# A hybrid decoder layer on eight cores: order of the first transfers, weight issue, table load, a bank of its own for a sum, and a last group in two halves

## The chip, the cores and the metric

The kernel runs on the 8 cores of one Trainium2 chip. Each core computes one batch element of a decoder layer; all run the same program on data of their own. The metric is the device time of the slowest core in microseconds (us). TensorE (PE) multiplies, VectorE (DVE) and ScalarE (ACT) work on tiles between, GpSimd (POOL) issues the weight loads and does some tiles, and the sync engine (SP) issues the other transfers.

## What is computed

```python
h   = RMSNorm(x)                                   # x: 2048 tokens x 1024, f32, one batch element per core
q_a, k_a, v_a, q_r, f_r, i_r, g_r = h @ W_in
A   = sliding-window attention (window 128, sinks, partial rotary by positions)
R   = gated linear recurrence in chunks of 64 (HGRN2), 4 heads of 128
x   = x + concat(RMSNorm(A), RMSNorm_head(R) * silu(g_r)) @ W_out
x   = x + CrossAttn(RMSNorm(x), RMSNorm(mem))      # 4 heads, 256 memory tokens
x   = x + SwiGLU(RMSNorm(x))                       # 2816 hidden
y   = RMSNorm_final(x)
```

## The kernel before

Activations stand transposed: channels on the 128 partitions, tokens along the row. The 2048 tokens are four groups (g) of 512, and a group's x is eight tiles `X[g][:, c, :]` of 128 x 512 f32. Every engine has a program of its own, written out by hand in its order; semaphores tie them together. `Buf.take`, `fill` and `back` keep who has a buffer.

**Start.** SP loads the parameters, then the eight tiles of x of group 0 (`in_x00` to `in_x07`) with the positions (`pos_load(0)`) after the second. ScalarE squares each tile as it lands (`square`, L887), TensorE sums the squares with a matrix of ones (`one_sum`, L391), ScalarE makes the reciprocal root as a logarithm and an exponential (`root`, L877 and L880, into NR). DVE turns positions into angles in nine instructions (`tables`, L1243 to L1265), which stand in its order ahead of the normalised activations H (`scaled`, L1216). POOL waits for the sixth tile and then issues weights through slots: seven units of group 0 (k, v, qr, q0 to q3), then sixteen of the recurrence (`hg`: f, q, v, g for four heads). The seven go through a ring of six slots, so q3 takes the slot of k and POOL waits until TensorE is done with k.

**Halves.** The mixing stage is eight halves; half `hi` starts items 2hi and 2hi+1 of the recurrence and finishes items c = 2hi-2 and d = 2hi-1. TensorE's order in half 1 is: f, `hg_T(c)`, f, `hg_U(c)`, `hg_A(c)`, q, `hg_T(d)`, q, `hg_A(d)`, g, `hg_U(d)` (L523), `hg_O(c)`, g, then slots with v, attention scores (`swa_sc`), and `hg_SS(c)`, a slot, `hg_SS(d)` (L566), `swa_av`. Between them lie the sums of squares for the next group (`half_sums`). In halves 0 and 2 the slot between the two hg_SS is empty. On DVE, half 1 interleaves the eight steps of the recurrence state (`hg_rec(c)`, L1322, ending with EB, L1327) with the nine table instructions for the positions of group 1; `hg_U(d)` writes the banks that `hg_rec(c)` reads, so it waits for EB. `hg_SS` sums into PSUM bank 3 and `hg_root` on ScalarE reads it; both items use bank 3. Bank 5 holds every second score tile of `swa_sc`, `hg_A` of even and `hg_O` of even items.

**SP behind the start.** `rope_rows(g)` copies rotated rows of k and q, then SP waits for hg weight q of head 3, loads x of group 1, then the positions of group 1; then it waits for hg weight g of head 3 and loads x of group 2.

**End.** The last third of the feed-forward part is eight output tiles m for each group, seven matmuls each (`down`, `proj_add`, L469), in three banks by turns. DVE adds each to x (`add_x`, L1286), ScalarE squares it (L1196), TensorE sums the group's squares (`fin_sums`, L828) after two tiles of the next group, and DVE scales the group before, two tiles after each of adds 4 to 7 (`scaled`, L1216). Behind the last group stand its root, eight scalings and the stores.

Of the kernel before, what the change touches and what calls it, by code (L numbers as in the profile page):

```python
# [12 lines left out]
DM = 1024  # L13
# [347 lines left out]

def _ffn_order(t):
# [5 lines left out]

FFN_ORDER = [_ffn_order(t) for t in range(3)]
# [3 lines left out]
def pe_program(nc, M, P):  # L373
# [188 lines left out]
    def hg_SS(i):  # L562
        j = i % 2
        pe.wait_ge(*P.kd[j].full(("o2", i)))
        pe.wait_ge(*PS[3].take(("ss", i)))
        pe.matmul(M.PS[3][:, :], lhsT=ONES, rhs=M.KD[j][:, :], start=True, stop=True).then_inc(*T["pe_hg"].tick())  # L566
        PS[3].fill(("ss", i), T["pe_hg"])
# [255 lines left out]
    def fin_sums(g, cs):  # L823
        for c in cs:
            pe.wait_ge(*P.fq[c].full((g, c)))
            if c == 0:
                pe.wait_ge(*PS[3].take(("fin", g)))
            pe.matmul(M.PS[3][:, :], lhsT=ONES, rhs=M.FQ[c][:, :], start=c == 0, stop=c == 7).then_inc(*T["pe_sum"].tick())  # L828
            P.fq[c].back((g, c), T["pe_sum"])
            if c == 7:  # L830
                PS[3].fill(("fin", g), T["pe_sum"])
# [29 lines left out]
    for g in range(NGRP):  # L861
        for m in range(8):
            down(2, m, g, len(THIRDS[2]))
            if g >= 1 and m == 1:
                fin_sums(g - 1, range(8))
            if g == NGRP - 1 and m >= 3:
                fin_sums(g, [m - 3])
    fin_sums(NGRP - 1, range(5, 8))


def act_program(nc, M, P):
# [125 lines left out]
    def hg_root(i):  # L997
        root(("ss", i), 3, P.ro[i % 2], M.RO[i % 2], G, 1.0 / 128)
# [100 lines left out]
    act.activation(out=M.ES[:, :], in_=M.PRM[:, 58:62], func=AF.Exp).then_inc(*T["act_set"].tick("es"))  # L1099
    for c in range(8):  # L1100
# [776 lines left out]
```

## Time and profile before

| | us |
|---|---|
| median of 3 runs | 1027.65 |
| lowest, highest | 1026.62, 1100.91 |
| the profiled execution, device time | 1027.78 |
| its span, slowest core (core 2) | 1026.7 |
| spans of the eight cores | 1019.6 to 1026.7 |
| mean granted TensorE clock of core 2 | 0.976 |
| busy: TensorE, weight load, DVE, ScalarE, POOL | 948.6, 454.7, 478.3, 406.1, 233.3 |

The span is the time from the first to the last instruction of one core in one profiled execution. Rows and views are of the slowest core. Busy time of TensorE near its span means that what stands between its matmuls counts; busy time of the others counts only where TensorE waits for it. A granted clock of 1.00 is 2.4 GHz and 0.50 is 1.2 GHz.

### The profile page before, as it was taken

What the parts mean: (1) busy time and instruction counts of PE and PEld (TensorE: products, weight loads), DVE (VectorE), ACT (ScalarE), POOL (GpSimd) and SP (SyncE); (2) the same over time, 40 slices, a digit from 0 to 9 for tenths busy, and PEclk for the clock granted to TensorE, in tenths of its full rate; (3) what the DMA queues carried; (4) which work ended last, traced back from release to release, by engine and by line L of the source; (5) the groups of instructions that cost most, each with busy time, mean ns of one, the idle gap of its engine ahead of it and who ended that gap; (6) DMA issues with size and microseconds to landing.
All of it is one profiled execution on the core that took longest, in us unless ns stands there. A gap on an engine that the chain in (4) does not pass through costs nothing.

```text
span 1026.7 us, 17089 instructions; the slowest of 8 cores (1019.6 to 1026.7 us)
## 1 busy us (share of the span) xinstructions
PE 948.6 (92%) x5112; PEld 454.7 (44%) x5206; DVE 478.3 (47%) x820; ACT 406.1 (40%) x730; POOL 233.3 (23%) x379
## 2 busy tenths in 40 slices
PE   3975969999999898999999999999999999999994
PEld 0533445446455543444444444444444444444442
DVE  4217577588577565255554312243121243112376
ACT  4563887877777652333245111100111100111342
POOL 1333253453456374331121100000000100000000
PEclk9987989999999999999999999999999999999998
DMA  7991115515654865300054622221122221000035
GB/s 143 155 217 65 29 14 133 98 32 136 120 110 77 155 102 95 52 1 1 1 94 72 103 42 41 41 37 29 29 41 41 44 44 28 0 1 1 1 121 207
DMA packets 38982, 70.69 MB, mean 69 GB/s; under 512 B 3824, under 2 KB 7664, under 8 KB 38896
## 3 DMA queue, kind: packets, MB, share of 16 engines
q0 software_dynamic: 25488, 45.82, 28.4%
q1 hardware_dynamic: 13408, 23.76, 6.9%
q8 instruction: 49, 0.80, 0.3%
q14 instruction: 37, 0.30, 0.1%
HBM read 106.33 MB, written 8.39 MB: 112 GB/s over the span
## 4 chain that ended last, share of the span: by engine, by line
PE 79%; DVE 6%; DMA 5%; issue 5%; ACT 3%; POOL 0%; SPq 0%; DVEq 0%; ACTq 0%; POOLq 0%
PE PS L846 29%; PE PS L469 24%; PE PS L415 13%; DMA T<-pos 3%; PE PS L428 2%; PE PS L391 2%; DMA W<-wu 2%; PE PS L722 1%; DVE H L1216 1%; PE PS L742 1%; DMA X<-xT 1%; DVE X L1216 1%; PE PS L600 1%; PE PS L582 1%; DVE PT L1360 1%
## 5 line engine op out<-in xcount | busy, mean ns | idle before, releaser
L846 PE MATMUL PS<-HTF,W 128*128 128x512 bf16 x1381 | 303.3, 379 | 2.1 <-DVE HTF L1216 0.7
L415 PE MATMUL PS<-H,W 128*128 128x512 bf16 x806 | 201.7, 390 | 16.4 <-DVE H L1216 12.7
L846 PEld LDWEIGHTS PS<-HTF,W 128*128 128x128 bf16 x1408 | 137.7, 98 | 167.2 <-issue 1.4
L1185 ACT ACTIVATE GS<-PS 128x512 f32<-128x512 f32 x88 | 52.6, 598 | 345.5 <-PE PS L846 345.4
L1576 POOL DMA_DIRECT2D W<-wu x176 | 94.3, 552 | 407.8 <-PE PS L846 177.6
L1550 DVE TENSOR_TENSOR HID<-PS,GS 128x512 bf16<-128x512 f32 x88 | 60.9, 692 | 232.7 <-PE PS L846 232.2
L469 PE MATMUL PS<-HID,W 128*128 128x512 bf16 x691 | 152.9, 379 | 0.7
L1286 DVE TENSOR_TENSOR X<-PS,X 128x512 f32<-128x512 f32 x128 | 88.1, 690 | 93.9 <-PE PS L469 93.1
L415 PEld LDWEIGHTS PS<-H,W 128*128 128x128 bf16 x832 | 79.7, 99 | 114.5 <-issue 34.0
L469 PEld LDWEIGHTS PS<-HID,W 128*128 128x128 bf16 x704 | 68.9, 98 | 83.1
L1598 POOL TENSOR_SCALAR SGB<-ST,LG 128x128 bf16<-128x128 f32 x112 | 46.8, 418 | 111.2 <-DVE ST L1322 100.1
L469 PE MATMUL PS<-XO,W 128*128 128x512 bf16 x250 | 59.0, 379 | 0.3
L1657 POOL TENSOR_TENSOR NQ<-X 128x512 bf16<-128x512 f32 x40 | 41.2, 1067 | 64.0 <-PE PS L391 46.3
L1216 DVE SCALAR_TENSOR_TENSOR H<-X,PRM,NR 128x512 bf16<-128x512 f32 x64 | 49.0, 816 | 4.2 <-ACT NR L880 4.1
L1360 DVE TENSOR_TENSOR PT<-E,CB 128x512 bf16<-128x512 bf16 x62 | 39.5, 660 | 14.6 <-ACT E L1004 9.3
L391 PE MATMUL PS<-NQ,CB 128*128 128x512 bf16 (+1 forms) x100 | 29.3, 387 | 17.3 <-DMA CB<-cst 9.1
L428 PE MATMUL PS<-W,H 128*128 128x128 bf16 x640 | 43.7, 234 | 0.0
L428 PEld LDWEIGHTS PS<-W,H 128*128 128x128 bf16 x640 | 41.6, 106 | 3.4 <-issue 1.7
L469 PEld LDWEIGHTS PS<-XO,W 128*128 128x128 bf16 x256 | 25.1, 98 | 30.2
L887 ACT ACTIVATE NQ<-X 128x512 bf16<-128x512 f32 x56 | 32.3, 621 | 14.2 <-DMA X<-xT 11.5
L1004 ACT ACTIVATE E<-PS 128x512 bf16<-128x512 f32 x62 | 34.2, 596 | 9.2 <-DVE PT L1360 5.6
L1322 DVE SCALAR_TENSOR_TENSOR ST<-ST,LG,PS 128x128 f32<-128x128 f32 x96 | 33.1, 344 | 7.6 <-POOL SGB L1598 3.1
(126 smaller groups left out, 929.2 us busy)
## 6 DMA issues: line engine op xcount, KB each, us to landing
W<-wu POOLq DMA_DIRECT2D x160, 256.0 KB, 6.5
X<-xT SPq DMA_DIRECT2D x10, 1024.0 KB, 10.7
yT<-X SPq DMA_DIRECT2D x6, 1024.0 KB, 4.2
W<-wu POOLq DMA_DIRECT2D x16, 224.0 KB, 3.4
X<-xT SPq DMA_DIRECT2D x8, 256.0 KB, 9.0
yT<-X SPq DMA_DIRECT2D x4, 512.0 KB, 4.0
T<-pos SPq DMA_DIRECT2D x4, 256.0 KB, 6.7
MEMX<-memT SPq DMA_DIRECT2D x1, 1024.0 KB, 5.8
```

The source lines that it names most:

```text
L391: pe.matmul(M.PS[3][:, 0:ncol], lhsT=ONES, rhs=M.NQ[b][:, 0:ncol], start=c == 0, stop=c == 7).then_inc(*T["pe_sum"].tick())
L415: mm = pe.matmul(M.PS[pb][:, :], lhsT=w[:, c * 128:(c + 1) * 128], rhs=h[:, c, :], start=c == 0, stop=c == 7)
L428: mm = pe.matmul(M.PS[pb][:, tt * 128:(tt + 1) * 128], lhsT=h[:, c, tt * 128:(tt + 1) * 128], rhs=w[:, c * 128:(c + 1) * 128], start=c == ...
L469: mm = pe.matmul(M.PS[pb][:, :], lhsT=w[:, c * 128:(c + 1) * 128], rhs=src(c), start=c == 0, stop=c == nk - 1)
L846: mm = pe.matmul(M.PS[pb][:, :], lhsT=w[:, c * 128:(c + 1) * 128], rhs=M.HTF[g][:, c, :], start=c == 0, stop=c == 7)
L1185: act.activation(out=M.GS[pair % 2][:, :], in_=M.PS[pa][:, :], func=AF.Silu).then_inc(*T["act_gate"].tick())
L1216: dve.scalar_tensor_tensor(out=dst[:, c, 0:ncol], in0=src[:, c, 0:ncol], scalar=M.PRM[:, col:col + 1], in1=M.NR[:, 0:ncol], op0=ALU.mult, ...
L1286: dve.tensor_tensor(out=M.X[g][:, m, :], in0=M.PS[pb][:, :], in1=M.X[g][:, m, :], op=ALU.add).then_inc(*T["dve_x"].tick(key))
L1360: dve.tensor_tensor(out=M.PT[idx][:, :].rearrange("p (a b) -> p a b", a=4), in0=M.E[idx % 2][:, :].rearrange("p (a b) -> p a b", a=4), in1 ...
L1550: dve.tensor_tensor(out=M.HID[:, jj, g * G:(g + 1) * G], in0=M.PS[pa + 1][:, :], in1=M.GS[pair % 2][:, :], op=ALU.mult).then_inc(*T["dve_m ...
L1576: pool.dma_start(out=M.W[:, s, 0:n], in_=M.wu[unit_of(key), :, 0:n]).then_inc(*T["w%d" % s].tick())
L1598: pool.tensor_scalar(out=M.SGB[j][:, c, :], in0=M.ST[c % 4][:, :], scalar1=M.LG[j][:, c * 64 + 63:c * 64 + 64], scalar2=1.0, op0=ALU.mult, ...
```

## The change

Five edits.

1. SP issues the positions of group 0 behind all eight x tiles, and those of group 1 right behind the rope rows of group 0. The load of x of group 1 waits for hg weight q of head 1 in place of head 3 and stands behind the positions.
2. POOL starts weights after the fourth x tile (`in_x03`) in place of the sixth. q3 of group 0 leaves the ring and goes to slot 15, which hg weight g of head 3 takes later; that weight, the last of the 23, now waits for q3.
3. ScalarE gets one logarithm on one column, ahead of the first squares.
4. `hg_SS` and `hg_root` of odd items use PSUM bank 5.
5. The last third's output stage runs over five pieces, `FIN`: three whole groups and two halves of 256 tokens of group 3. Product, add, square, sum, root, scaling and store of a half have 256 columns. Stores of the halves are two tiles each, 256 KB.

```diff
 def _ring():
-    lst = [(x, 0) for x in QKV]
+    lst = [(x, 0) for x in QKV[0:6]]
 ...
+    if key == ("q3", 0):
+        return slot_of(("hg", "g", 3))
 ...
+def hg_sbank(i):
+
+    return 3 + 2 * (i % 2)
 ...
+FIN = [(0, 0, G), (1, 0, G), (2, 0, G), (3, 0, G // 2), (3, G // 2, G // 2)]
 ...
     def hg_SS(i):
-        j = i % 2
+        j, sb = i % 2, hg_sbank(i)
         pe.wait_ge(*P.kd[j].full(("o2", i)))
-        pe.wait_ge(*PS[3].take(("ss", i)))
+        pe.wait_ge(*PS[sb].take(("ss", i)))
 ...
+    def fin_down(p, m):
+        g, t0, n = FIN[p]
+        wkey, key = ("ffn", FFN_BASE[2] + 2 * len(THIRDS[2]) + m), ("fin", p, m)
+        w = weight(wkey)
+        pb = P.dense(key)
+        for c in range(len(THIRDS[2])):
+            if m == 0:
+                pe.wait_ge(*T["dve_mix"].at(("hid", 2, c, g)))
+            if c == 0:
+                pe.wait_ge(*PS[pb].take(key))
+            mm = pe.matmul(M.PS[pb][:, 0:n], lhsT=w[:, c * 128:(c + 1) * 128], rhs=M.HID[:, c, g * G + t0:g * G + t0 + n], start=c == 0, stop=c == len(THIRDS[2]) - 1)
 ...
-    for g in range(NGRP):
+    last = len(FIN) - 1
+    for p in range(len(FIN)):
         for m in range(8):
-            down(2, m, g, len(THIRDS[2]))
-            if g >= 1 and m == 1:
-                fin_sums(g - 1, range(8))
-            if g == NGRP - 1 and m >= 3:
-                fin_sums(g, [m - 3])
-    fin_sums(NGRP - 1, range(5, 8))
+            fin_down(p, m)
+            if p >= 1 and m == 1:
+                fin_sums(p - 1, range(8))
+            if p == last and m >= 3:
+                fin_sums(p, [m - 3])
+    fin_sums(last, range(5, 8))
 ...
     def hg_root(i):
-        root(("ss", i), 3, P.ro[i % 2], M.RO[i % 2], G, 1.0 / 128)
+        root(("ss", i), hg_sbank(i), P.ro[i % 2], M.RO[i % 2], G, 1.0 / 128)
 ...
+    act.activation(out=M.NR[:, 0:1], in_=M.PRM[:, 0:1], func=AF.Ln, scale=0.0, bias=1.0).then_inc(*T["act_set"].tick())
     for c in range(8):
         square("n1", 0, c, 4, M.X[0][:, c, :], x_ready(0, c))
 ...
+    for p in range(len(FIN)):
+        fin_squares(p, range(2))
+        if p > 0:
+            fin_root(p - 1)
+        fin_squares(p, range(2, 8))
+    fin_root(len(FIN) - 1)
 ...
+    for p in range(len(FIN)):
         for m in range(8):
-            add_x(("hid", 2, m, g), g, m)
-            if g >= 1 and m >= 4:
-                scaled("fin", g - 1, ALL[2 * m - 8:2 * m - 6], M.X[g - 1], M.X[g - 1])
-    scaled("fin", NGRP - 1, ALL, M.X[NGRP - 1], M.X[NGRP - 1])
+            fin_add(p, m)
+            if p >= 1 and m >= 4:
+                fin_scaled(p - 1, ALL[2 * m - 8:2 * m - 6])
+    fin_scaled(len(FIN) - 1, ALL)
 ...
-    pool.wait_ge(*T["in_x05"].at(0))
+    pool.wait_ge(*T["in_x03"].at(0))
 ...
         sp.dma_start(out=M.X[0][:, c, :], in_=M.xT[c * 128:(c + 1) * 128, 0:G]).then_inc(*T["in_x0%d" % c].tick(0))
-        if c == 1:
-            pos_load(0)
+    pos_load(0)
     rope_rows(0)
-    sp.wait_ge(*P.w[slot_of(("hg", "q", 3))].full(("hg", "q", 3)))
+    pos_load(1)
+    sp.wait_ge(*P.w[slot_of(("hg", "q", 1))].full(("hg", "q", 1)))
     for k in range(2):
         x_load("1", 1, 1, k)
-    pos_load(1)
 ...
-    for g in range(NGRP):
-        n = 4 if g < NGRP - 1 else 2
+    for p, (g, t0, nt) in enumerate(FIN):
+        n = 4 if nt == G else 2
```

## Rows read from the trace of the kernel before

**Rows 1.** Page, busy tenths of TensorE in 40 slices of 25.7 us.
```profile
PE   3975969999999898999999999999999999999994
```

**Rows 2.** Waits of the whole run: engine, line, waited for; us in total, times, longest.
```profile
DVE T L1243 <- DMA T<-pos: 14.9, 2, 8.8
```

**Rows 3.** Chain that ended last, 0 to 135 us: start us, us, what.
```profile
32.14 18.41 DMA W<-wu
...
51.71 26.06 DMA T<-pos
```

**Rows 4.** Timeline, 50 to 90 us: start us, us, instruction, idle before and its releaser.
```profile
50.61 1.05 SPq L1676 DMA_DIRECT2D X<-xT  x2
...
65.24 1.15 ACT L887 ACTIVATE NQ<-X 128x512 bf16<-128x512 f32 x2 [3.24 <-DMA X<-xT]
...
77.86 0.43 DVE L1243 CAST T<-T 128x512 f32<-128x512 int32 x1 [8.76 <-DMA T<-pos]
...
82.69 0.15 DVE L1327 COPY EB<-LG 128x1 f32<-128x1 f32 x1
...
83.02 0.61 PE L523 MATMUL PS<-VR,KD 64*128 64x128 bf16 x8 [6.73 <-DVE EB L1327]
...
84.52 3.09 PE L415 MATMUL PS<-H,W 128*128 128x512 bf16 x8
...
87.76 0.60 ACT L953 ACTIVATE SG<-PS 128x512 f32<-128x512 f32 x1 [9.53 <-PE PS L415]
```

**Rows 5.** Windows: us, busy per engine (instructions), granted clock, DMA share, GB/s.
```profile
28.00:30.00 2.00, 1.95 (x20) 1.65 (x20) 0.21 (x1) 0.44 (x1) 2.00 (x4) 1.00 0.26 47
84.00:87.00 3.00, 3.00 (x15) 1.26 (x13) 2.17 (x8) 0.00 (x0) 2.02 (x6) 0.50 0.02 5
```

**Rows 6.** Timeline, 0 to 30 us: the start.
```profile
11.11 0.43 DVE L1243 CAST T<-T 128x512 f32<-128x512 int32 x1 [6.11 <-DMA T<-pos]
...
13.47 3.21 ACT L887 ACTIVATE NQ<-X 128x512 bf16<-128x512 f32 x5 [1.04 <-DMA X<-xT]
...
15.27 3.19 POOL L1576 DMA_DIRECT2D W<-wu  x6 [13.03 <-DMA X<-xT]
15.49 0.69 DVE L1265 TENSOR_TENSOR COS<-T,COS 128x512 f32<-128x512 f32 x1
...
17.55 1.28 ACT L877 ACT_TABLE_LOAD   x1 [0.86 <-PE PS L391]
...
20.27 5.39 DVE L1216 SCALAR_TENSOR_TENSOR H<-X,PRM,NR 128x512 bf16<-128x512 f32 x8 [4.09 <-ACT NR L880]
...
26.93 9.00 POOL L1576 DMA_DIRECT2D W<-wu  x17 [8.48 <-PE PS L415]
```

**Rows 7.** Timeline, near 116 us: the odd hg_SS of half 1.
```profile
116.00 0.38 PE L566 MATMUL PS<-KD,CB 128*128 128x512 bf16 x1 [0.34 <-ACT RO L877]
```

**Rows 8.** Chain, 345 to 352 us: matmuls of 256 columns.
```profile
346.93 1.75 PE PS L684 x16
```

**Rows 9.** Groups by shape, 256 columns: line, instruction, count, busy, mean ns, idle before.
```profile
L1216 DVE SCALAR_TENSOR_TENSOR MN<-MEMX,PRM,NR 128x256 bf16<-128x256 f32 x8 | 3.5, 475 | 0.0
...
L887 ACT ACTIVATE NQ<-MEMX 128x256 bf16<-128x256 f32 x8 | 3.0, 410 | 0.0
```

**Rows 10.** Timeline, 1000 to 1023 us: the last group.
```profile
1000.16 0.63 ACT L1196 ACTIVATE FQ<-X 128x512 bf16<-128x512 f32 x1 [1.29 <-DVE X L1286]
...
1011.43 0.69 DVE L1286 TENSOR_TENSOR X<-PS,X 128x512 f32<-128x512 f32 x1
...
1013.36 0.69 DVE L1286 TENSOR_TENSOR X<-PS,X 128x512 f32<-128x512 f32 x1
...
1016.91 5.39 DVE L1216 SCALAR_TENSOR_TENSOR X<-X,PRM,NR 128x512 f32<-128x512 f32 x8 [1.55 <-ACT NR L880]
```

**Rows 11.** Page, DMA issues: KB each, median us from issue to landing.
```profile
yT<-X SPq DMA_DIRECT2D x6, 1024.0 KB, 4.2
...
yT<-X SPq DMA_DIRECT2D x4, 512.0 KB, 4.0
```

More of the change, by code:

```diff
@@ L821, in down, with fin_sums @@
             done(wkey)
-    def fin_sums(g, cs):
+    def fin_down(p, m):
[9 more added lines that the diff above has]
+            mm = pe.matmul(M.PS[pb][:, 0:n], lhsT=w[:, c * 128:(c + 1) * 128], rhs=M.HID[:, c, g * G + t0:g * G + t0 + n], start=c == 0, stop=c == len(THIRDS[2]) - 1)
+        mm.then_inc(*T["pe_proj"].tick(key))
+        PS[pb].fill(key, T["pe_proj"])
+        if p == len(FIN) - 1:
+            done(wkey)
+    def fin_sums(p, cs):
+        n = FIN[p][2]
         for c in cs:
-            pe.wait_ge(*P.fq[c].full((g, c)))
+            pe.wait_ge(*P.fq[c].full((p, c)))
             if c == 0:
-                pe.wait_ge(*PS[3].take(("fin", g)))
-            pe.matmul(M.PS[3][:, :], lhsT=ONES, rhs=M.FQ[c][:, :], start=c == 0, stop=c == 7).then_inc(*T["pe_sum"].tick())
-            P.fq[c].back((g, c), T["pe_sum"])
+                pe.wait_ge(*PS[3].take(("fin", p)))
+            pe.matmul(M.PS[3][:, 0:n], lhsT=ONES, rhs=M.FQ[c][:, 0:n], start=c == 0, stop=c == 7).then_inc(*T["pe_sum"].tick())
+            P.fq[c].back((p, c), T["pe_sum"])
             if c == 7:
-                PS[3].fill(("fin", g), T["pe_sum"])
+                PS[3].fill(("fin", p), T["pe_sum"])
     pair = 0
@@ L1560, in dve_program, with fin_add, fin_scaled @@
                     add_x(("hid", t, m, g), g, m)
-    for g in range(NGRP):
+    def fin_add(p, m):
+        g, t0, n = FIN[p]
+        key = ("fin", p, m)
+        pb = P.bank[key]
+        dve.wait_ge(*PS[pb].full(key))
+        x = M.X[g][:, m, t0:t0 + n]
+        dve.tensor_tensor(out=x, in0=M.PS[pb][:, 0:n], in1=x, op=ALU.add).then_inc(*T["dve_x"].tick(key))
+        PS[pb].back(key, T["dve_x"])
+    def fin_scaled(p, cs):
+        g, t0, n = FIN[p]
+        if cs[0] == 0:
+            dve.wait_ge(*P.nr.full(("fin", p)))
+        for c in cs:
+            x = M.X[g][:, c, t0:t0 + n]
+            dve.scalar_tensor_tensor(out=x, in0=x, scalar=M.PRM[:, GCOL["fin"] + c:GCOL["fin"] + c + 1], in1=M.NR[:, 0:n],
+                                     op0=ALU.mult, op1=ALU.mult).then_inc(*T["dve_h"].tick(("fin", c, p)))
+        if cs[-1] == 7:
+            P.nr.back(("fin", p), T["dve_h"])
+    for p in range(len(FIN)):
         for m in range(8):
-            add_x(("hid", 2, m, g), g, m)
-            if g >= 1 and m >= 4:
-                scaled("fin", g - 1, ALL[2 * m - 8:2 * m - 6], M.X[g - 1], M.X[g - 1])
-    scaled("fin", NGRP - 1, ALL, M.X[NGRP - 1], M.X[NGRP - 1])
+            fin_add(p, m)
+            if p >= 1 and m >= 4:
+                fin_scaled(p - 1, ALL[2 * m - 8:2 * m - 6])
+    fin_scaled(len(FIN) - 1, ALL)
 def pool_program(nc, M, P):
@@ L1718, in sp_program @@
     x_load("3", 3, 3, 1)
-    for g in range(NGRP):
-        n = 4 if g < NGRP - 1 else 2
+    for p, (g, t0, nt) in enumerate(FIN):
+        n = 4 if nt == G else 2
         for k in range(0, 8, n):
-            sp.wait_ge(*T["dve_h"].at(("fin", k + n - 1, g)))
-            sp.dma_start(out=M.yv[:, k:k + n, g * G:(g + 1) * G], in_=M.X[g][:, k:k + n, :]).then_inc(*T["out_y"].tick("all"))
+            sp.wait_ge(*T["dve_h"].at(("fin", k + n - 1, p)))
+            sp.dma_start(out=M.yv[:, k:k + n, g * G + t0:g * G + t0 + nt], in_=M.X[g][:, k:k + n, t0:t0 + nt]).then_inc(*T["out_y"].tick("all"))
     sp.wait_ge(*T["out_y"].at("all"))
```

22 lines of the change are left out of this document (10 added, 12 removed).

## The prediction

> **What bounds the kernel now.** I read the page first. TensorE is busy 9 tenths or more in most slices [rows 1], so work off that engine counts only where TensorE stands still. The reader is to look for the slices that are not 9: the first, the third and fourth, a few behind them, and the last. The change touches exactly the first four slices, some single waits up to slice 15, and the end; from 545 to 960 us TensorE runs without a gap and nothing there is touched.
>
> The waits come next: the vector engine (DVE) stood 14.9 us in two pieces for the positions, 8.8 of it at once [rows 2], and that is no engine's own work. The chain of waits says why: a weight issued at 32.14 landed 18.41 us later; only then did the SP queue issue the next x and, behind it, the positions, which took 26.06 us to land [rows 3]. The timeline shows what hung on them. The squares of the second group began only at 65.24, when x landed (issued at 50.61); the first table operation on the positions ran at 77.86, although the state update ahead of it was long done; EB followed at 82.69 and hg_U (L523) at 83.02, for which TensorE had stood 6.73 us; the hg projection after it took 3.09 us where eight matmuls elsewhere take 1.73; the silu that reads it came at 87.76 [rows 4]. In that stretch the granted clock was 0.50, the lower level, 1.2 GHz, right after TensorE had stood for almost 7 us [rows 5].
>
> **The change, part by part.**
>
> *Positions ahead of the next x.* The wait removed is for a transfer, so I ask what the stretch does when x and positions are there. After the change the positions of group 1 go out when the rope rows of group 0 are issued, at about 39.4, and x for group 1 right behind, since the weight they wait for is the 11th of 23. Weights: before, eleven of them moved between 30 and 50.55, 1.86 us each; the DMA share of 0.26 from 28 to 30 shows the hole in front of them, while POOL stood until 26.93 for a ring place [rows 5, 6]. With no held place 22 weights go out in one go and only hg g3 waits, for q3 at about 38. If the stream starts at 15 it has moved 13.1 at 39.4, and 9.9 are left. Before, x (1 MB) landed 14.6 us after its issue beside this stream (50.61 to 65.24), 72 KB per us. At that rate positions (0.26 MB) land near 43 and the first x half near 58, the second at 60 to 73. ScalarE asks for the first at 62 and for the second at about 71.5. So the transfers are off the path. The tightest weight is not near either: hg q2 is the 16th and lands at about 45 to 50, needed at 66.
>
> The Trainium skill (DMA: Bandwidth & Descriptors, "Queues, rings and completion order") says that each DMA engine takes turns between the queues packet by packet. By that rule an early x could halve the weights' rate to 3.7 us each; the 20th would land near 65 instead of 53, its use is at 76, and the sum stays as it is.
>
> Now the stretch itself, from before's own durations. hg_T and f3 end at 65.3; with x there, hg_U and hg_A of the even item run to 66.2, then 1.7 for q2, 0.5 for sums, 0.2, 1.8 for q3, 0.3, 1.8 for g: TensorE is at hg_U of the odd item at 73.2. DVE starts its mask at 66.5, needs 0.7 + 0.35, and then the 5.0 us that it took from 77.86 to 82.84: EB at 72.6. So hg_U comes at 73.2 instead of 83.02, 9.8 us earlier. Then hg_O and g at full clock: g ends at 76.05 where it ended at 87.6, 1.3 us more by the clock and 0.3 by the shorter way into it. ScalarE is free at 75.7, so the silu of L953 moves from 87.76 to 76.2: **−11.5 us**. What follows it (sine, table load, logarithm, norm, the next H) hangs on that silu and moves along. Bounds: 6.7 (TensorE's own wait alone) and 12.5 (the clock stays up in the next low stretch too).
>
> *Head.* The positions of group 0 move behind all eight x tiles. Before, c3 landed at 13.4 and the rest near 15; the nine transfers together are the same bytes, so the last of them, now the positions, lands near 15. The x tiles come one place earlier: the squares end about 0.64 earlier, and the table load of 1.28 ahead of the logarithm is gone, so NR is there near 18.3 instead of 20.2. But DVE works in order: the table chain, which took from 11.11 to 16.18, stands in front of H. It now runs from 15.0 to 20.1, and H starts at about 20.2 where it started at 20.27 [rows 6]. The early table load (1.28, now in ScalarE's wait for x) is hidden behind DVE's own chain: **0**. What is late next is the positions. Bounds: −1 (they land at 14) and +1 (at 16); without the tables in front it would be −1.9.
>
> *Bank.* The odd hg_SS no longer waits for the logarithm of the even one. At 116.00 it had stood 0.34 us for it [rows 7]; there are four such places in halves 1, 2, 3 and 5 (three at 0.3, one near 0.5 with the exponential of bank 5 the next to end). Afterwards swa_av follows, whose masks are ready. **−1.3**, bounds 0 and −2.
>
> *Last group in halves.* Matmuls of 256 columns: 16 take 1.75 us, 0.11 each, so 112 cost 12.3 where 56 long ones cost 12.1 [rows 8]. Short forms save less than half: scaling 0.475 where a long one alone takes 0.75, the square 0.41 against 0.64 [rows 6, 9]. In the chain of DVE a long scaling takes 0.66 (eight in 5.39), and a step of an add and two scalings was 1.93 (1011.43 to 1013.36), so a long add takes 0.60 [rows 10]. With halves a short add is 0.33, a short scaling 0.39. Half one still carries the long scaling of group 2. Its last square was at 1000.16; two short tiles stand ahead of its sums instead of two long ones, so these end at 1001.15, and behind two short squares, logarithm and exponential (0.60 + 0.63) its NR is there at 1004.05. Then a step is 0.33 + 1.32 = 1.65, while TensorE makes a tile in 0.76. Four steps end at 1010.4; TensorE stands about 2.4 us for banks meanwhile. Half two: the sums of half one wait for its last square and end near 1010, three more tiles with a sum between follow, TensorE gives the fifth at 1012.8, then four steps of 0.33 + 0.78 end at 1017.3, the last add at 1016.55, against 1014.05 before. From last add to first scaling was 2.86; square, logarithm and exponential are 0.2 shorter each, 2.2. Eight scalings take 3.2 for 5.4: 1018.75 to 1021.95, against 1022.30. So the halves give only 0.35 on DVE, because the same 16 additional instructions slow the steps ahead. The last store is half the bytes: 1024 KB took 4.2 and 512 KB 4.0 [rows 11], so the size counts little by itself, but the short ones queue less behind each other at the end; I take 0.5 between 0.1 and 1. Together **−0.85**. Bounds: −4 (DVE never sets the pace) and +4 (below).
>
> Sum against the profiled execution: 1026.7 − 11.5 + 0 − 1.3 − 0.85 = 1013.05 span; 1.1 us lie around it (1027.78 against 1026.7), so 1014.1, given as 1014. That execution is 0.13 above the median, 1027.65. The other cores spread over 7 us, and the slow ones are those that wait longest for positions, so the slowest gains in full.
>
> **Rivals.**
> - *The clock falls in the last group.* TensorE stands 0.9 and 1.5 us between short tiles. For it: the 3.09 us after the long stand [rows 4, 5]. Against: these stands are short and TensorE is busy two thirds. If the clock falls at 1010, the six last tiles take 1.5 us instead of 0.75 each: +5, so 1019. The Trainium skill (TensorE: Matmul & The Clock Gate, "A second HAM failure mode: psum-queue depth-cycling") says that small idles between groups of matmuls that cycle through PSUM banks can bring the low clock; that is this case, and rows 5 show only the fall after a long stand.
> - *Only the visible wait goes.* Something else, such as ScalarE's order of work, holds hg_U soon after, and the change gives 6.7 and half of the rest: 1027.8 − 6.7 − 0.6 = 1020.5.
> - *More comes loose*: clock up in the next stretches and DVE not the pace at the end: 1007 and below.
> - *The head collides; slower.* POOL now starts after c3. If its weights move while c4 to c7 and the positions (1.3 MB) still do, these go at the 72 KB per us of above: 18 us from 12.5, positions at 30.5, H at 35.7 instead of 20.27, +15.4, time 1029. It turns the result slower once positions land past about 29. Against it: x is through by 15, and a weight issued at 12.3 needs its own way first. A short overlap would cost 1 to 5 us.
>
> **How the numbers follow.** Forecast 56%, clock 16%, visible wait only 13%, more 8%, head collision 7% (slower than before 3 of them). Range 1007.5 to 1021: it takes in the forecast and the two rivals up to 1020.5 and leaves out the rest. About 2% is what a measurement of this kernel can tell from no change, 20.6 us: below 1007.1 is 6%, above 1048 is 1%, the rest 93% within.
>
> **What would show it.** Right: no wait of DVE for positions in half 1, hg_U of the odd item near 73, the following g at full clock; H of group 0 at about 20 with DVE idle before the tables, not after; no wait of the odd hg_SS for RO; last scaling at about the same distance from the start of the last group as before. Wrong: squares at 62 still waiting for x; the first positions later than 16; granted clock under 1 after the start of the last group; DVE idle in it.

## The result and the profile after

The changed kernel takes 1018.4 us (median), the kernel before 1027.5 beside it: ratio 0.9901, 95% interval [0.9888, 0.9914]. Forecast were 1014.0 us, 13.65 less; measured are 9.1 less. The profiled execution has a span of 1017.3 us on its slowest core, core 7; before it was core 2 with 1026.7. (In some executions of any kernel one die runs slower throughout; the ratios, and every median and mean span in the tables below, leave these out, and without them the two medians above are 1017.7 and 1027.3.)

The page after, TensorE's busy tenths, against [rows 1]: the third slice went from 7 to 8, the fourth from 5 to 7, the sixth from 6 to 7, the fourteenth from 8 to 9 and the last from 4 to 6; the first fell from 3 to 2.

```profile
PE   2987979999999998999999999999999999999996
```

To see where the time went I cut every core's execution at four points that both traces have: the start of the first scaling into H of group 0, the same of group 1, the start of the first product into HID (the feed-forward part, FFN), and the end of the last scaling. The five stretches, us:

| stretch | mean of 8 cores, before | after | core 2 before | core 7 after | forecast |
|---|---|---|---|---|---|
| start to first H (head) | 19.70 | 20.95 | 20.27 | 22.35 | 0 |
| to first H of group 1 (half 1) | 72.61 | 63.44 | 74.93 | 64.20 | −11.5 |
| to first HID (halves 2 and on) | 458.14 | 459.01 | 458.02 | 459.13 | −1.3 |
| to the end of the last scaling | 469.08 | 469.32 | 469.08 | 469.31 | −0.35 |
| to the end of the span | 3.60 | 2.43 | 4.40 | 2.31 | −0.5 |
| span | 1023.12 | 1015.14 | 1026.7 | 1017.3 | −13.65 |

Core 2 against core 7, column by column: +2.1, −10.7, +1.1, +0.2, −2.1. So half 1 gave nearly what was forecast; what is missing is 2.1 us in the head and 2.4 (+1.1 for −1.3) between group 1's first H and the FFN.

**Half 1, core 7 after.** Timeline, 40 to 88 us, against [rows 4]:

```profile
42.48 0.56 SPq L1732 DMA_DIRECT2D T<-pos  x1
...
64.38 1.13 ACT L914 ACTIVATE NQ<-X 128x512 bf16<-128x512 f32 x2
...
70.07 0.42 DVE L1275 CAST T<-T 128x512 f32<-128x512 int32 x1
...
74.88 0.15 DVE L1359 COPY EB<-LG 128x1 f32<-128x1 f32 x1
...
75.73 0.40 PE L532 MATMUL PS<-VR,KD 64*128 64x128 bf16 x8
...
77.08 1.89 PE L424 MATMUL PS<-H,W 128*128 128x512 bf16 x8 [0.18 <-issue]
...
79.11 0.60 ACT L980 ACTIVATE SG<-PS 128x512 f32<-128x512 f32 x1 [1.01 <-PE PS L424]
```

(`SPq` is the issue of a transfer on SP's queue.) Neither the squares nor the cast of the positions waits for a transfer; hg_U of the odd item (now L532) waits for nothing, and the hg projection behind it runs its eight matmuls in 1.89 us at full clock where they took 3.09. Less the 2.08 us that this core's head is later, EB is at 72.8 (forecast 72.6), hg_U at 73.65 (73.2), the silu at 77.03 (76.2).

**Head, core 7 after.** Timeline, 0 to 30 us, against [rows 6]:

```profile
1.52 5.82 SPq L1745 DMA_DIRECT2D X<-xT  x8
7.38 0.48 SPq L1732 DMA_DIRECT2D T<-pos  x1
...
4.93 1.28 ACT L1127 ACT_TABLE_LOAD   x1
...
11.33 11.89 POOL L1629 DMA_DIRECT2D W<-wu  x22 [9.10 <-DMA X<-xT]
...
15.18 1.26 ACT L914 ACTIVATE NQ<-X 128x512 bf16<-128x512 f32 x2 [2.44 <-DMA X<-xT]
...
17.24 0.43 DVE L1275 CAST T<-T 128x512 f32<-128x512 int32 x1 [12.07 <-DMA T<-pos]
18.00 0.63 ACT L907 ACTIVATE NR<-NR 128x512 f32<-128x512 f32 x1
21.61 0.69 DVE L1297 TENSOR_TENSOR COS<-T,COS 128x512 f32<-128x512 f32 x1
22.35 5.39 DVE L1248 SCALAR_TENSOR_TENSOR H<-X,PRM,NR 128x512 bf16<-128x512 f32 x8
```

NR is there at 18.63. The scaling into H starts at 22.35, without idle time before it: DVE had been making the tables since 17.24, and it works in order. The positions came at 17.24, not at 15.

**Tail, core 7 after.** DVE's timeline, 1000 to 1015 us, against [rows 10]:

```profile
999.50 0.42 DVE L1600 TENSOR_TENSOR X<-PS,X 128x256 f32<-128x256 f32 x1
...
1001.15 0.42 DVE L1600 TENSOR_TENSOR X<-PS,X 128x256 f32<-128x256 f32 x1
...
1005.81 0.42 DVE L1600 TENSOR_TENSOR X<-PS,X 128x256 f32<-128x256 f32 x1 [0.97 <-PE PS L842]
...
1008.06 0.42 DVE L1600 TENSOR_TENSOR X<-PS,X 128x256 f32<-128x256 f32 x1
...
1009.18 0.43 DVE L1600 TENSOR_TENSOR X<-PS,X 128x256 f32<-128x256 f32 x1
...
1011.73 3.26 DVE L1609 SCALAR_TENSOR_TENSOR X<-X,PRM,NR 128x256 f32<-128x256 f32 x8 [1.33 <-ACT NR L907]
```

A step of the first half of the tokens takes 1.65 us (999.50 to 1001.15), one of the second 1.12 (1008.06 to 1009.18): the forecast had 1.65 and 1.11. The last scaling ends at 1014.99 and the span 2.3 later. The page's DMA issues, against [rows 11]:

```profile
yT<-X SPq DMA_DIRECT2D x8, 256.0 KB, 2.3
```

### The profile page after: what moved, and what is told of

Read it like the earlier page. It is cut to its first block, busy times and chain, and to the rows that moved or that the text cites. A ratio compares the mean times of both kernels' runs of the same rounds, so it can differ in the third digit from the quotient of the medians.

```text
span 1017.3 us, 17406 instructions; the slowest of 8 cores (1013.4 to 1017.3 us)
## 1 busy us (share of the span) xinstructions
PE 958.3 (94%) x5270; PEld 461.1 (45%) x5270; DVE 481.0 (47%) x836; ACT 407.1 (40%) x741; POOL 233.0 (23%) x379
## 4 chain that ended last, share of the span: by engine, by line
PE 86%; DVE 6%; issue 4%; ACT 3%; DMA 1%; SPq 1%; POOL 0%; DVEq 0%; ACTq 0%; POOLq 0%
PE PS L872 30%; PE PS L478 20%; PE PS L424 16%; PE PS L842 4%; PE PS L437 4%; PE PS L400 2%; PE PS L731 1%; PE PS L751 1%; DVE H L1248 1%; PE PS L609 1%; DMA T<-pos 1%; DVE X L1609 1%; DVE PT L1392 1%; PE PS L591 1%; PE PS L617 1%
## 5 line engine op out<-in xcount | busy, mean ns | idle before, releaser
L424 PE MATMUL PS<-H,W 128*128 128x512 bf16 x832 | 206.8, 391 | 15.5 <-DVE H L1248 13.9
L1582 DVE TENSOR_TENSOR HID<-PS,GS 128x512 bf16<-128x512 f32 x88 | 60.9, 692 | 232.7 <-PE PS L872 232.2
L478 PE MATMUL PS<-HID,W 128*128 128x512 bf16 x480 | 103.9, 379 | 0.0
L1318 DVE TENSOR_TENSOR X<-PS,X 128x512 f32<-128x512 f32 x96 | 66.2, 690 | 74.5 <-PE PS L478 74.5
L478 PEld LDWEIGHTS PS<-HID,W 128*128 128x128 bf16 x480 | 47.0, 98 | 56.6
L842 PE MATMUL PS<-HID,W 128*128 128x512 bf16 (+1 forms) x280 | 50.3, 336 | 0.7 <-DVE X L1600 0.6
L437 PEld LDWEIGHTS PS<-W,H 128*128 128x128 bf16 x640 | 42.5, 108 | 3.4 <-issue 1.7
L400 PE MATMUL PS<-NQ,CB 128*128 128x512 bf16 (+1 forms) x104 | 29.9, 387 | 14.7 <-DMA CB<-cst 8.9
L842 PEld LDWEIGHTS PS<-HID,W 128*128 128x128 bf16 x280 | 27.0, 98 | 23.0 <-issue 1.3
(131 smaller groups left out, 1025.4 us busy)
## 6 DMA issues: line engine op xcount, KB each, us to landing
X<-xT SPq DMA_DIRECT2D x10, 1024.0 KB, 10.6
```

The costliest lines, as they stand in the source:

```text
L400: pe.matmul(M.PS[3][:, 0:ncol], lhsT=ONES, rhs=M.NQ[b][:, 0:ncol], start=c == 0, stop=c == 7).then_inc(*T["pe_sum"].tick())
L424: mm = pe.matmul(M.PS[pb][:, :], lhsT=w[:, c * 128:(c + 1) * 128], rhs=h[:, c, :], start=c == 0, stop=c == 7)
L437: mm = pe.matmul(M.PS[pb][:, tt * 128:(tt + 1) * 128], lhsT=h[:, c, tt * 128:(tt + 1) * 128], rhs=w[:, c * 128:(c + 1) * 128], start=c == ...
L478: mm = pe.matmul(M.PS[pb][:, :], lhsT=w[:, c * 128:(c + 1) * 128], rhs=src(c), start=c == 0, stop=c == nk - 1)
L842: mm = pe.matmul(M.PS[pb][:, 0:n], lhsT=w[:, c * 128:(c + 1) * 128], rhs=M.HID[:, c, g * G + t0:g * G + t0 + n], start=c == 0, stop=c == l ...
L1318: dve.tensor_tensor(out=M.X[g][:, m, :], in0=M.PS[pb][:, :], in1=M.X[g][:, m, :], op=ALU.add).then_inc(*T["dve_x"].tick(key))
```

## The experiments

All start from the kernel after, and line numbers are those of its trace. Ratios are to the kernel before, in the same session. The slowest of eight cores scatters by 1 to 3 us from run to run, so next to the median I give the mean span, over the eight cores and all comparable executions. The kernel after, measured in two sessions, has 1014.3 and 1014.1. The mean span scatters too: between single executions of one kernel it differs by 0.5 to 3.4 us. e1 to e4, e5 to e8 and e9 to e12 were three sessions on three chips, in which the kernel before had mean spans of 1023.2, 1025.4 and 1023.8; of the experiments' sessions the kernel after stood in the last alone, as e12. So a difference of about 1 us in a mean span is weak by itself, across sessions above all, and the stages carry the argument.

**What freed half 1?** Two parts of the change could have: SP's new order, and the weight stream without a held place. `e2_sp1_old` takes the first back, `e6_ring_old` the second, `e9_both_old` both.

```diff
 e2, e9:
-    pos_load(1)
-    sp.wait_ge(*P.w[slot_of(("hg", "q", 1))].full(("hg", "q", 1)))
+    sp.wait_ge(*P.w[slot_of(("hg", "q", 3))].full(("hg", "q", 3)))
     for k in range(2):
         x_load("1", 1, 1, k)
+    pos_load(1)
 e6, e9:
-    lst = [(x, 0) for x in QKV[0:6]]
+    lst = [(x, 0) for x in QKV]
-    if key == ("q3", 0):
-        return slot_of(("hg", "g", 3))
```

> The changed kernel with SP's order behind the start undone: x of group 1 waits for hg weight q of head 3 again and the positions of group 1 go out behind x. The weight issue without a held place stays. Theory A (the place of the positions and x in SP's queue is what paid): DVE waits for the positions in half 1 again, 4 to 8 us, hg_U of the odd item comes at 78 to 81 instead of 72 to 75.7, time 1023 to 1027. Theory B (the earlier weight stream paid, since it cleared the DMA engines): the positions land before 70 anyway and the time is within 1.5 us of 1018.4.

> The kernel after, with the held ring place for q3 put back: POOL stops before its 23rd weight... as in the kernel before, while the earlier start (after the fourth x tile) and SP's new order stay. Theory A (either edit of the pair is enough; with SP's new order the x of group 1 waits only for hg q1, which is the 11th weight): positions at about 43 to 45, no stall of the vector engine in half 1, the stage from the first scaling of group 0 to that of group 1 stays at 63.4 +- 1, time 1018.4 +- 1.5. Theory B (the hole in the weight stream is what makes everything behind it late, whatever SP's order): the hole comes back ahead of 30 us, hg q1 lands after 48, x after 62, and the stage grows by 5 us or more, time 1023 or above. The run also tells whether the stretches at the lower clock between group 1's first scaling and the FFN, which are longer after the change than before (31 us of them a core against 24), follow the shifted ring: with the old ring they would be near 24 and that stage 0.8 us shorter.

> The kernel after, with both parts that could free half 1 undone together: the held ring place for q3 is back and SP issues x of group 1 behind hg q3 and the positions behind x, as before. Each of them undone alone left the half-1 stage (first scaling of group 0 to that of group 1) at 62.6 to 62.7 us, mean over the cores. Theory A (the two are interchangeable: one of them is enough, and only both together make x and positions late): the stall returns in full, the vector engine waits for positions of group 1 at about 77, the stage is 72 to 73 us and the time 1018.4 + 9 = 1027, within 2 of the kernel before. Theory B (something else in the change removed the stall, such as the earlier start of the weights after the fourth x tile): the stage stays near 63, time 1018.

| kernel | median us | ratio [95%] | half-1 stage, mean (range) | mean span |
|---|---|---|---|---|
| after | 1017.7 | 0.9901 [0.9888, 0.9914] | 63.44 (61.6 to 64.4) | 1014.3 |
| e2_sp1_old | 1017.6 | 0.9898 [0.9883, 0.9912] | 62.70 (60.7 to 64.4) | 1014.3 |
| e6_ring_old | 1017.7 | 0.9885 [0.9870, 0.9900] | 62.57 (60.9 to 64.3) | 1014.2 |
| e9_both_old | 1028.9 | 1.0031 [1.0003, 1.0058] | 72.73 (70.3 to 75.4) | 1024.4 |

The same kernel again (e12_after_again, below) has 62.32 in this stage, so differences of 1 us between the first three rows mean nothing; the 9 to 10 us of the last row do.

DVE's waits for positions in the whole run: us in total, times, longest; e2_sp1_old (core 6), e6_ring_old (core 6), then e9_both_old (core 2), a fence each:

```profile
DVE T L1275 <- DMA T<-pos: 10.4, 1, 10.4
```

```profile
DVE T L1273 <- DMA T<-pos: 12.0, 1, 12.0
```

```profile
DVE T L1273 <- DMA T<-pos: 21.5, 2, 11.9
```

Once is the head's; a second time comes only with both taken back, as its timeline has it:

```profile
80.25 0.43 DVE L1273 CAST T<-T 128x512 f32<-128x512 int32 x1 [9.69 <-DMA T<-pos]
```

In that kernel SP issues x of group 1 at 52.24 (core 2); in e2 at 43.98 although it waits for q3 again, since q3 is among the weights that went out early; in e6 the positions go at 41.99 and x at 43.03 although the stream has its hole again, since q1 has landed by then. So either part alone is worth the whole 9 to 10 us and the other nothing on top. Theory B of e2 (the stream, not the order) was half the truth; theory A of e6 and of e9 was the whole.

The last row has a second lesson. e9_both_old keeps every other part of the change, and in the profiled execution its mean span is 1023.14, against 1023.12 for the kernel before: head +1.2, everything behind DVE's last scaling −1.3, the rest within 0.4. (The 1024.4 of the table takes in three executions of nine in which two cores took some 10 us more than the others; the other six have 1023.3.) So what the change brings on balance is half 1: the head takes back what the end gives, and what the bank gives goes to a lower clock, as shown below.

**The head.** Four runs. `e1_pos_early` puts the positions of group 0 behind the second x tile again; `e5_pool_x05` starts the weights after the sixth x tile again; `e10_pos_early_x05` does both; `e7_no_ln` leaves the early logarithm out; `e8_pos_early_no_ln` is e1 without it.

```diff
 e1, e8, e10:
-    pos_load(0)
+        if c == 1:
+            pos_load(0)
 e5, e10:
-    pool.wait_ge(*T["in_x03"].at(0))
+    pool.wait_ge(*T["in_x05"].at(0))
 e7, e8:
-    act.activation(out=M.NR[:, 0:1], in_=M.PRM[:, 0:1], func=AF.Ln, scale=0.0, bias=1.0)
```

> The changed kernel with one edit: the positions of group 0 go out behind the second x tile again; everything else stays. Theory A (DVE's table chain behind the late positions is what sets the first H): positions land near 10 as before the change, the tables are done near 15, H waits for NR alone. NR has no table load in front any more, so H starts at 18 to 19.5 on the cores where the changed kernel had 19.9 to 22.4; the whole run is 1.5 to 3 us shorter than the changed kernel's 1018.4. Theory B (the early weight traffic is what delays the start, whatever is last in the queue): the last x tiles land as late as the positions did, 15 to 17, the squares and NR move back with them, H starts at 20 to 22 and the time stays within 0.7 us of 1018.4.

> The kernel after, with POOL starting its weights after the sixth x tile again instead of the fourth. Theory A: the first positions land late (mean over the cores 15.8) partly because the weights issued from about 12 share the DMA engines with the last x tiles and with them. Then they land near 15 here, the first scaling into H starts at about 20.2 instead of 20.95 (mean over the cores), and the mean span falls by 0.7 us; the median goes to about 1017.7. Theory B: a weight's own way to its first byte covers the two x tiles, and the positions are late by their place behind 2 MB of x alone: positions stay within 0.3 us of 15.8, and nothing moves by more than 0.3 us. A later weight start could also cost: the odd half-1 items do not wait for weights in the kernel after, so I expect 0 from that side.

> Positions of group 0 behind the second x tile (as in e1_pos_early, where the first scaling came at 18.90, mean over the cores) and the weights after the sixth x tile (as in e5_pool_x05, which moved it by -0.5). Theory A (the x tiles themselves are slowed by weights that move beside the last of them, and the squares' end sets the head once the positions are early): the first scaling at about 18.4, mean span 0.5 below e1_pos_early, median 1015. Theory B (a weight's own way covers the two tiles): same as e1_pos_early within 0.3 us.

> The kernel after without the early logarithm, so that ScalarE loads its table between the last square and the root of the first norm. Both theories of the head agree here: in the kernel after the first scaling into H waits for the tables that the vector engine makes from the positions (NR is ready at 18.6 on core 7, the scaling starts at 22.35), so the load of 1.28 us is hidden and the early load is worth nothing: head and time within 0.3 us of 20.95 and 1018.4. If it is worth something here, the squares' end and not the positions set the head: +1.3.

> Positions of group 0 behind the second x tile again, and no early logarithm: the head of the kernel before with the rest of the change. Against e1_pos_early (positions early, logarithm early), where H waited for ACT's NR and started at 18.90 (mean over the cores), the table load of 1.28 us now lies between the sums and the root: H at 20.2, time 1.3 us above that run's 1015.4, so about 1016.6 and still 1.7 below the kernel after. If the early load bought nothing there either, H stays at 18.9.

| kernel | median us | ratio [95%] | positions used | first H | mean span |
|---|---|---|---|---|---|
| after | 1017.7 | 0.9901 [0.9888, 0.9914] | 15.80 | 20.95 | 1014.3 |
| e1_pos_early | 1015.4 | 0.9871 [0.9855, 0.9886] | 10.23 | 18.90 | 1011.2 |
| e5_pool_x05 | 1016.7 | 0.9877 [0.9862, 0.9892] | 15.29 | 20.43 | 1013.4 |
| e10_pos_early_x05 | 1015.4 | 0.9872 [0.9857, 0.9887] | 10.39 | 19.21 | 1011.0 |
| e7_no_ln | 1017.1 | 0.9880 [0.9864, 0.9895] | 15.43 | 20.59 | 1012.7 |
| e8_pos_early_no_ln | 1017.0 | 0.9875 [0.9856, 0.9894] | 10.19 | 20.54 | 1012.1 |

"Positions used" is the start of the first cast of them, mean over the cores as the next column.

e1_pos_early, DVE's timeline on core 0, 14 to 20 us:

```profile
15.20 0.69 DVE L1297 TENSOR_TENSOR COS<-T,COS 128x512 f32<-128x512 f32 x1
18.77 1.42 DVE L1248 SCALAR_TENSOR_TENSOR H<-X,PRM,NR 128x512 bf16<-128x512 f32 x2 [2.88 <-ACT NR L907]
```

With the positions early the table chain is done at 15.9, DVE stands 2.88 us for NR, and H starts 2 us sooner on the mean core. The mean span falls by 3.1; what goes beyond the 2 lies in half 1 (0.7 us in the profiled execution), where the same kernel scatters by as much. So theory A of that run holds: the late positions, with the tables in front of H, are the loss in the head. e8 puts ScalarE's table load back in front of NR, here on core 6, 16 to 20 us:

```profile
16.74 1.28 ACT L904 ACT_TABLE_LOAD   x1 [0.87 <-PE PS L400]
18.04 0.60 ACT L904 ACTIVATE NR<-PS 128x512 f32<-128x512 f32 x1
18.73 0.63 ACT L907 ACTIVATE NR<-NR 128x512 f32<-128x512 f32 x1
```

and H moves from 18.90 to 20.54, the 1.28 of the load and 0.36 more, which the run does not explain. So the early load pays 1.3 us at the head with the positions early, and nothing with them late (e7: 20.59). That e7 is a little faster than the kernel after all the same, against what was expected of it, has another cause, further down. The two parts of the change stood against each other: the one made ScalarE's chain shorter, the other made DVE's chain the longer one.

The weights' start is a small matter: e5 has its positions and H 0.5 us sooner on the mean core, as the sharing theory wanted; its mean span is 0.8 lower, which is within the scatter. e10 against e1 shows no gain (mean span 0.2 lower, H 0.3 later), which is the other theory's outcome. The windows of core 7 after show the weights beside the other transfers (columns as in [rows 5]):

```profile
10.00:12.00 2.00, 1.47 (x3) 0.26 (x3) 0.00 (x0) 1.52 (x3) 0.67 (x2) 1.00 1.02 300
12.00:14.00 2.00, 1.39 (x3) 0.21 (x2) 0.00 (x0) 0.74 (x2) 2.00 (x5) 1.00 0.96 208
14.00:16.00 2.00, 0.05 (x1) 0.08 (x1) 0.00 (x0) 0.82 (x2) 2.00 (x4) 1.00 0.96 128
16.00:18.00 2.00, 1.11 (x2) 0.13 (x2) 0.66 (x2) 1.03 (x2) 2.00 (x5) 1.00 1.13 160
```

The DMA engines are busy throughout, and from 12 on they move 128 to 208 GB/s. Before (core 2), the x tiles and positions moved at 319 between 10 and 12 with no weights beside them, and from 14 on 31 GB/s were left:

```profile
10.00:12.00 2.00, 0.59 (x1) 0.10 (x1) 0.78 (x2) 0.20 (x1) 0.00 (x0) 1.00 1.01 319
14.00:16.00 2.00, 1.60 (x3) 0.31 (x3) 1.69 (x4) 1.93 (x4) 0.73 (x2) 1.00 0.08 31
```

The Trainium skill (DMA: Bandwidth & Descriptors, "Queues, rings and completion order") says that a DMA engine takes turns between its queues packet by packet. By that rule the last x tiles and the positions lose time to each weight issued from 11.3 on. The trace agrees as far as it goes: the rate fell from 300 to 208 and 128 GB/s, and the positions came at 17.24 on this core. In e5 the weights still start before the positions have landed (at 13.89 on its core 7, the positions used at 15.31), so no run has the positions last and the weights clear of them, and how much of the delay is theirs beyond the 0.5 us stays open.

**The bank.** `e3_bank_old` gives the odd hg_SS the shared bank again.

```diff
-    return 3 + 2 * (i % 2)
+    return 3
```

> The changed kernel with hg_SS and hg_root of the odd items on bank 3 again. Theory A (the prediction's term): four waits of the odd hg_SS for RO come back, 0.3 to 0.5 each, and the time is about 1.3 us longer, 1019.7. Theory B (the wait was passed on, since what follows the odd hg_SS is paced by ScalarE and the masks, and the stretch from the second H to the feed-forward part got no shorter with the change): RO waits come back in the list of waits, that stretch stays within 0.4 us of the changed kernel's, and the time stays within 0.5 us of 1018.4.

1018.7 us, ratio 0.9910 [0.9894, 0.9927]; mean span 1015.4, 1.1 to 1.3 above the kernel after; the stage from group 1's first H to HID 459.88 against 459.01. So the edit is worth about 1 us net. hg_SS stood in all 6.7 us for ScalarE before (first fence) and 6.7 in e3 (second; us in total, times, longest):

```profile
PE PS L566 <- ACT RO L877: 5.1, 4, 4.1
PE PS L566 <- ACT RA L877: 1.6, 6, 0.3
```

```profile
PE PS L575 <- ACT RA L904: 4.1, 7, 2.1
PE PS L575 <- ACT RO L904: 2.6, 4, 1.6
```

In the kernel after it is 5.2, none of it for RO:

```profile
PE PS L575 <- ACT RA L904: 4.1, 7, 2.1
PE PS L575 <- ACT E L1031: 1.1, 1, 1.1
```

**Why that stage is longer than before all the same.** It has the bank's gain and yet went from 458.14 to 459.01. The granted clock explains it. (Below, times at 1.2 GHz are read from the clock records of the traces. The expectations of e11 and e12 say 7.2 us for what these give as 6.8: twice what the rounded mean over 40 us lacks.) The windows of core 7 after, 396 to 412 us (313 to 325 us behind its group 1's first H; before, the same work on core 2 lies at 409 to 421):

```profile
400.00:404.00 4.00, 2.75 (x8) 0.85 (x8) 2.19 (x4) 0.66 (x2) 0.00 (x0) 0.62 1.10 191
404.00:408.00 4.00, 4.00 (x11) 1.42 (x10) 0.00 (x0) 1.12 (x2) 0.00 (x0) 0.53 0.61 113
408.00:412.00 4.00, 4.00 (x20) 1.85 (x19) 1.61 (x3) 1.23 (x2) 0.53 (x1) 1.00 0.14 12
```

and of core 2 before:

```profile
409.00:413.00 4.00, 2.83 (x8) 0.99 (x8) 1.71 (x3) 1.21 (x3) 0.00 (x0) 0.78 1.12 209
413.00:417.00 4.00, 4.00 (x16) 1.67 (x15) 0.69 (x1) 0.57 (x1) 0.00 (x0) 0.79 0.40 74
```

In both TensorE was busy 2.8 of 4 us, then fully, and the granted clock fell to 1.2 GHz. Where it is either 1 or 0.5, the time at the lower level is twice what the mean lacks: 1.8 + 1.7 us before and 3.0 + 3.8 after. Between 300 and 340 us behind that first H it is 3.4 us on all eight cores before and 6.8 on all eight after. In the 20 us behind it there are 6.8 to 10.2 us before and 10.2 on all cores after; between cores of one kernel that differ in it alone (e5: core 2 with 6.8, 456.90; core 6 with 10.2, 458.83) this costs 1.9 us.

Over the whole stage the mean core has 25.2 us at 1.2 GHz before and 30.7 after. Take half of a core's time at 1.2 GHz off its stage, and what is left is 442.8 to 444.0 us on all 96 cores of the twelve kernels with the new bank, and 445.0 to 446.3 on all 16 with the old one (before and e3). So the clock costs the stage about half the time spent at the lower level, some 2.8 us more after than before, and at equal clock the bank is worth about 2.1 us; e3, which differs from the kernel after in the bank alone, has 445.8 on the mean core against 443.6. hg_SS's own waits account for 1.5 of that; where the rest arises is not traced. The held ring place has no part in it: e6, for which 24 us at 1.2 GHz were thought possible, has 29.9.

The kernel e7_no_ln, whose stage is 457.17 instead of 459.01, gave the hint: without the early logarithm the 6.8 us are gone on six of eight cores. On core 6 the same place reads

```profile
398.00:402.00 4.00, 2.09 (x8) 0.84 (x9) 2.90 (x5) 0.49 (x1) 0.00 (x0) 1.00 1.12 206
402.00:406.00 4.00, 4.00 (x20) 1.76 (x19) 0.83 (x2) 1.10 (x3) 0.00 (x0) 1.00 0.74 137
```

The same eight matmuls, the same distance behind group 1's first H, and here the clock did not fall. It fell 75 us earlier instead, for 3.4 us, on the five cores of e7 that have none in this place; core 6:

```profile
324.00:328.00 4.00, 4.00 (x15) 1.24 (x12) 3.68 (x9) 2.92 (x9) 1.07 (x3) 0.61 1.09 142
```

So e7 has 27.3 us at 1.2 GHz in the stage on all eight cores, where the kernel after has 30.7 on all eight. `e11_exp_for_ln` puts a one-column exponential in the logarithm's place, and `e12_after_again` is the kernel after once more.

```diff
-    act.activation(out=M.NR[:, 0:1], in_=M.PRM[:, 0:1], func=AF.Ln, scale=0.0, bias=1.0)
+    act.activation(out=M.NR[:, 0:1], in_=M.PRM[:, 0:1], func=AF.Exp, scale=0.0, bias=0.0)
```

> The kernel after with an exponential of one column in the place of the early logarithm: the same instruction count and the same signal, but no table is loaded early. Taking the early logarithm out left the head alone and shortened the stage from group 1's first scaling to the FFN from 459.0 to 457.2 us, since other stretches ran at the lower clock. Theory A (the early table load itself, by what it shifts, decides which stretches fall): as without the logarithm, the stage is 457.2 and the 7.2 us at the lower clock between 300 and 340 us behind group 1's first scaling are gone on most cores; time 1017. Theory B (it is the additional instruction, not the load): the stage is 459.0 with the 7.2 us on all cores, time 1018.4.

> The kernel after, unchanged, as the measure of how far single results and the mean over the cores repeat: median 1018.4 within 1, mean span 1014.3 within 0.7; the 7.2 us at the lower clock between 300 and 340 us behind group 1's first scaling on all eight cores if they belong to the program, on some of them if they are chance.

e11: 1017.7 us, ratio 0.9898 [0.9883, 0.9912]; stage 458.85, 6.8 us on all eight cores. e12: 1017.7 us, 0.9897 [0.9880, 0.9913]; stage 458.56, 6.8 us on all eight. So it is not chance and not the table load; nor is it the chip, since e5 and e6, from the same chip and session as e7 and e8, have the 6.8 us on all cores. Of the kernels with the new bank, the ten that have one more ScalarE instruction at the start show 6.8 us on all 80 cores, the two without it (e7, e8) on 4 of 16; with the old bank (before, e3) it is 3.4 on all 16, with or without it. How one short instruction 400 us earlier does that stays open: nothing in the traces between shows it. What is shown is the price: on cores alike in the first 20 us, e7 and e8 with 3.4 us have 457.0 to 457.4 (four cores) and the kernel after with 6.8 has 458.8 to 459.2, 1.7 us more; within e8 alone, core 3 with 6.8 us has 459.06 against 456.96 to 457.38.

**The last group.** `e4_fin_whole` finishes it in one piece again.

```diff
-FIN = [(0, 0, G), (1, 0, G), (2, 0, G), (3, 0, G // 2), (3, G // 2, G // 2)]
+FIN = [(0, 0, G), (1, 0, G), (2, 0, G), (3, 0, G)]
-        n = 4 if nt == G else 2
+        n = 4 if p < len(FIN) - 1 else 2
```

> The changed kernel with the last group whole again (four pieces of 512 tokens, the last group's stores two tiles each, 512 KB). Theory A (halves give 0 to 0.5 us on DVE and about 1 in the last store): 1 us longer than the changed kernel, near 1019.4; from the first product of the feed-forward part to DVE's last scaling 469.1 us against 469.3, from there to the end of the span 3 to 4.4 against 2.3 to 2.8. Theory B (the halves lose more on DVE's pace than they give): the time is equal or up to 1 us shorter, 1017.4 to 1018.4.

1018.6 us, ratio 0.9904 [0.9889, 0.9919], mean span 1015.4, 1.1 to 1.3 above the kernel after with single executions from 1013.1 to 1016.5, so the whole run hardly shows the halves. The stages do: DVE's end comes 469.08 behind the first HID in one piece and 469.32 in halves, so the halves lose 0.24 there; behind DVE's end 4.36 us remain in one piece and 2.43 in halves, −1.93. Together the halves are worth 1.7 us. In e4_fin_whole (core 4) the last scaling looks as in [rows 10]:

```profile
1008.15 5.39 DVE L1609 SCALAR_TENSOR_TENSOR X<-X,PRM,NR 128x512 f32<-128x512 f32 x8 [1.55 <-ACT NR L907]
```

Eight scalings take 5.39 us there and 3.26 in halves, but the sixteen more short instructions ahead of them took the difference back.

## Why the prediction was right, and where it was not

The total was inside the range (1007.5 to 1021) and nearest to the rival at 1019 by number, but that rival's mechanism did not occur. Half 1, which is most of the forecast, came by the mechanism named. None of the other terms came at its size, and that they cancel in part is luck.

- **Half 1, −11.5: held.** Core 2 alone gained 11.50 (74.93 to 63.43), core 7 10.57. The mean core gained 9.2, since it waited less before. The silu, 2.08 us of head taken off, came at 77.03 for a forecast of 76.2. (The durations that the step lists from 66.2 add up to 72.5, not 73.2; EB at 72.6, which it names as well, leads to about the same place.) The step put it down to SP's order and the weight stream together; the runs show that each suffices by itself. The positions went out at 42.5 instead of 39.4, behind the last rope rows, and still nothing was late.
- **Head, 0: failed, +1.25 on the mean core and +2.1 between the slowest ones.** The step that failed is "the nine transfers together are the same bytes, so the last of them, now the positions, lands near 15". They are the same bytes, but no longer alone: weights moved beside them from about 12. On the mean core the positions were used at 15.80; starting the weights later (e5) gives 0.5 us of that back, and the rest is not isolated. The working had even the rule for what follows, a table chain of 5.1 us in front of H, and it held: 17.24 + 5.11 = 22.35. The mean core loses 0.4 more because the term was read on core 2, where H began at 20.27 before, not at the mean of 19.70. One of the text's own signs of being wrong came with it: first positions later than 16, on cores 1, 5 and 7. The rival of the collision had the right mechanism at a small size; it allowed 1 to 5 us for "a short overlap", and what e5 shows of it is 0.5. Positions used between 14.65 and 17.24 by core also made the head choose the slowest core, which the text took from half 1 alone.
- **Bank, −1.3: the waits went as forecast (6.7 to 5.2 us in all), the time did not.** e3 has the four waits for RO again, 2.6 us instead of 1.3; in the kernel after 1.1 us for an exponential stand in their place. By e3 the net is −0.9, at equal clock −2.1, and against the kernel before the stage grew by 0.9. The step that failed is the clock taken as given there: it was weighed only in the low stretch next to the stall and in the last group, and that other stretches might change by 2.8 us was no term.
- **Tail, −0.85: −0.9 for the mean core, by two errors.** DVE +0.24 instead of −0.35. The steps themselves and the last scalings came as forecast. What failed is "TensorE gives the fifth at 1012.8", 459.6 behind the first HID: it came at 460.1 (1005.81, with DVE standing 0.97 us for it), and everything behind it by as much later. What follows DVE's end −1.17 (e4: −1.93) instead of −0.5: a 256 KB store took 2.3 us where 512 KB took 4.0 (4.2 in e4) and 1024 KB 4.2, so size does count here.
- **The rival "clock falls in the last group": did not happen.** TensorE stood 0.65 and 0.85 us between the last sums, and the window of core 7 after from 1005 to 1010 has the clock at 1.00; it fell at 1011.9, behind TensorE's last matmul (1010.31):

```profile
1005.00:1010.00 5.00, 3.81 (x34) 3.03 (x31) 4.19 (x12) 2.02 (x6) 0.00 (x0) 1.00 0.65 234
```

The Trainium skill (TensorE: Matmul & The Clock Gate, "A second HAM failure mode: psum-queue depth-cycling") tells of small idles between groups of matmuls that bring the lower clock. For the last group the trace does not bear it out; near 400 us the clock did fall in this kernel, and in e7 the same matmuls with the same idles ran without a fall.

- **"Only the visible wait goes" and "more comes loose"** did not occur: half 1 gained 9.2 us on the mean core and 10.6 and 11.5 on cores 7 and 2, not 6.7, and behind it nothing more came loose, since the clock was lower there for longer.

## What to carry to other kernels

Before moving a transfer "to the end of the same bytes", ask what else starts to move in that time, and which engine's in-order chain hangs on the one moved: here it cost 2 us in front of a gain of 9, and e1_pos_early, with the old place, is the best version found, level with e10_pos_early_x05 (1015.4 us, 0.9871 [0.9855, 0.9886]). Where two edits aim at one stall, undo each alone and both together: here either suffices. And where the measure is the slowest of eight cores, read stage by stage on all of them, and take the time at the lower clock off first: the bank's 2.1 us and the halves' 1.7 were visible there and hardly in the median.

## What the runs showed of the hardware

- At one place of this program the stretch at 1.2 GHz is the same on every core: 6.8 us on 80 of 80 cores, 3.4 on all 16 with the old bank, 0 or 3.4 on 12 of 16 where one ScalarE instruction at the start is missing. One such difference is 1.7 to 1.9 us, as much as the halves brought.
- In this stage, where TensorE sets the pace, a microsecond at 1.2 GHz costs about half a microsecond: stages from 455.6 to 459.3 us become 442.8 to 444.0 on 96 cores once half their time at that level is taken off.
- A DMA share near 1 does not tell how much moves: 128 GB/s from 14 to 16 us in the kernel after with the weights among the transfers, 319 from 10 to 12 in the one before without weights, both at 0.96 or more.
- A table load of 1.28 us in front of a ScalarE operation cost those 1.28 us and no more: in e8 the next operation began at 18.04, 1.30 behind the load's start.
